# Turning the attention's probabilities by products with diagonals instead of mixing them and transposing by heads

## The chip, the cores and the metric

The kernel runs on one core of a Trainium2 chip. The metric is the device time of one launch in microseconds; the kernel before took 3126.02 us in the median of three runs (3125.41 to 3126.05). The engines are called by the profile's names: PE is TensorE's matmul side and PEld its weight loads, DVE is VectorE, ACT is ScalarE, POOL is GpSimd, SP only issues DMAs.

## The reference, cut to what matters

The program runs two blocks one after the other. The change lies in the second block, in the attention of its mixer, which is computed twice (two layers, `i` = 0 and 1). Each of four heads has two sets of queries and keys of 64 columns, and the two softmaxes are subtracted with a weight `lam`:

```python
def one_block(qblk):                       # 128 queries, 4 blocks
    s = jnp.einsum('bqhcd,bkhcd->bhcqk', qblk, k)      # c = 0, 1
    pr = jax.nn.softmax(s, axis=-1)                    # over 512 keys
    a = pr[:, :, 0] - lam * pr[:, :, 1]
    return jnp.einsum('bhqk,bkhe->bqhe', a, v)
o = rms_norm_2(o, subln_g) * (1.0 - lam_init)
...
mix = jnp.concatenate([y_hy, y_att, y_pool], axis=-1) @ w_out[i]
```

`y_hy` is a long convolution by a discrete Fourier transform, `y_pool` a pooling mixer. All of it is float32.

## The kernel before, in words

Every engine has its own instruction stream, written by a function per engine and part (`pe_...`, `act_...`, `dve_...`, `pool_...`), and the streams meet only by counted semaphores: `x.wait_ge(*y_done.at(event))`. The order on an engine is the order of the source; nothing is planned at run time. A wait at the head of an engine's stream holds all that stands behind it.

The attention of a layer is the loop `for it in range(18)` in `pe_attention2` (line 2331) and in the same loops of `act_mix` (2422), `dve_mix` (2568) and `pool_mix` (2854). In this text a turn of that loop is a **step**. Unit n = 4 * head + block, 0 to 15, is one block of 128 queries of one head. A step `it` below 16 computes the scores of unit `it` (two products, c = 0 and 1, into two of the PSUM banks 4 to 7), DVE takes the maximum of each row and negates it (`nm2`), and ACT takes the exponential, with the row sums, into `PB`, a ring of six tiles (three units). A step later DVE forms the reciprocals of the sums (`rs2`, the second one times minus `lam`).

The kernel before then mixes. POOL scales the second set (`p1`: 128x512), and DVE adds the first set times its reciprocal (`mix`, a scalar_tensor_tensor 128x512, one for each unit, into `AR`). When the four units of a head are mixed, `pe_turn2` (2388) transposes one block of 128 keys of all four (four transposes of 128x128), ACT copies the bank to `AT2` (`act_turned`, 2545), and `pe_value2` (2403) multiplies it by the values: a product of 128x128 weights and 512 columns, four of them adding up in bank 3. So step 6 + 4h + j turns key block j of head h.

After a head, `act_output` (2551) copies and squares the result, `pe_mean2` (2410) sums the squares by a product with a constant matrix, `act_mean` (2564) takes the root, `dve_output` (2722) a reciprocal of 128x512 and a product, and ACT and POOL split the result into a high and a low part for the output product (`act_put`, `pool_put`).

Around this, the same steps hold other work: two late heads of queries and keys on PE (steps 0 and 3), the forward transform (steps 1, 2, 4, 5), its terms on DVE and POOL (`dve_term`, `pool_term`, steps 3 to 15), six small DVE operations in one partition (`dve_middle`, step 11), and the four parts of the backward transform (`pe_back`, 2310; parts 0 and 1 in step 17, 2 and 3 behind the loop).

Weights come in units of eight 128x128 tiles. SP loads a unit into one of two `RAW` slots (`load_unit`, 388), ACT writes its high part (`hi_upto`, 398) and POOL its low part (`lo_upto`, 413). The two slots are held by the two units of the backward transform, which PE reads raw, until parts 1 and 3 are done; the units `wout` 0 and 1 of the output product are loaded into them after that. The output product (`pe_outputs`, 500) begins when the root of head 3 is taken and takes the eight parts of the input in `OUT_ORDER` (line 30), two output blocks at a time, each with three products.

All PE operations of the kernel stand at line 105 (matmul) or 108 (transpose), since a helper records them; DVE's mix is at 126, POOL's scaling at 123, ACT's operations at 114. In the profile an operand after the arrow is named moving operand first: `PS<-IDT,RTX` is a transpose of mixed probabilities, `PS<-SCR,BF` a product of values with 512 columns, `PS<-BF 64*128` a score, `PS<-RAW,RTX` a backward part, `PS<-SCR,MEAN` a mean. A product of plain float32 has two records, each with its own weight load; a transpose has one.

Of the kernel before, what the change touches and what calls it, by code (L numbers as in the profile page):

```python
# [29 lines left out]
OUT_ORDER = (6, 7, 2, 3, 0, 1, 4, 5)  # L30
# [200 lines left out]
def build(nc, io, out):  # L231
    ctx = ExitStack()
    with ctx:
# [1956 lines left out]
        AT2, ON, ORR = [scr(5), scr(7)], [scr(4), scr(6)], [scr(8), scr(8), scr(8), scr(1)]  # L2190
        OM = [PS[:, b, :] for b in (1, 1, 5, 6)]
        AR = [RTX[:, a + 512 * q:a + 512 * q + 512] for a, n in ((16384, 4), (10240, 2), (14336, 2)) for q in range(n)]
        PB = [uflat[:, 512 * k:512 * k + 512] for k in range(6)]

# [5 lines left out]
        QK_AT = {0: 3, 3: 7}  # L2200
        FORWARD_BANK = (1, 2, 3, 1, 2, 3, 1, 0)
# [129 lines left out]
        def pe_attention2(pe, i):  # L2331
# [7 lines left out]
            for it in range(18):  # L2339
# [11 lines left out]
                for h, j in turned_at(it):  # L2351
                    pe_turn2(pe, i, h, j)
# [12 lines left out]
                for h, j in valued_at(it):  # L2365
                    pe_value2(pe, i, h, j)
                if it in (11, 15):
                    pe_mean2(pe, i, (it - 11) // 4)
            pe_value2(pe, i, 2, 3)
            pe_back(pe, i, 2)  # L2370
            pe_turn2(pe, i, 3, 0)
            pe_turn2(pe, i, 3, 1)
            pe_back(pe, i, 3)
            pe_value2(pe, i, 3, 0)
            pe_mean2(pe, i, 2)
            pe_turn2(pe, i, 3, 2)
            pe_value2(pe, i, 3, 1)
            pe_turn2(pe, i, 3, 3)
            pe_value2(pe, i, 3, 2)
            pe_value2(pe, i, 3, 3)  # L2380
# [4 lines left out]
        def turn_bank(h, j):  # L2385
            return PS[:, 7 if h == 3 and j % 2 else 1, :]

        def pe_turn2(pe, i, h, j):
            tb = turn_bank(h, j)
            if h == j == 0:  # L2390
                pe.wait_ge(*act_done.at(("ft", i, 6)))
            elif h < 3:
                pe.wait_ge(*act_done.at(("aT", i, h, j - 1) if j else ("aT", i, h - 1, 3)))
            else:
                pe.wait_ge(*act_done.at(("aT", i, 3, j - 2) if j >= 2 else ("aT", i, 2, 3)))
            if j == 2 and h in (1, 2):
                pe.wait_ge(*act_done.at(("or", i, h - 1)))
            for q in range(4):
                pe.wait_ge(*dve_done.at(("mix", i, 4 * h + q)))
                t = pe.transpose(tb[:, q * P:q * P + P], AR[(4 * h + q) % 8][:, j * P:j * P + P], IDT[:, :])  # L2400
            t.then_inc(*pe_done.done(("aT", i, h, j)))
# [20 lines left out]
        def act_mix(act, i):  # L2422
# [45 lines left out]
            for it in range(18):  # L2468
                for h, j in turned_at(it):
                    act_turned(act, i, h, j)  # L2470
                if it < 16:
                    for c in range(2):
                        q = 2 * (it % 2) + c
                        if it >= 3:
                            act.wait_ge(*dve_done.at(("mix", i, it - 3)))
                        act.wait_ge(*dve_done.at(("nm2", i, it)))
                        act.activation(PB[(2 * it + c) % 6], PS[:, 4 + (2 * it + c) % 4, :], ACT.Exp, bias=nm2[:, q:q + 1],
                                       scale=0.125, accum_out=ss2[:, q:q + 1]).then_inc(*act_done.done(("exp2", i, it, c)))
# [6 lines left out]
                for n in FORWARD_AT.get(it, ()):  # L2485
                    act_forward(act, i, n)
                if it in (10, 14):
                    act_output(act, i, (it - 10) // 4)
                if it in (11, 15):
                    act_mean(act, i, (it - 11) // 4)  # L2490
                if it in (13, 17):
                    h = (it - 13) // 4
                    act_put(act, i, 2 + h, ON[h], dve_done.at(("y", i, 2 + h)))
            act_output(act, i, 2)
            act_turned(act, i, 3, 0)
            act_turned(act, i, 3, 1)
            act_mean(act, i, 2)
            act_turned(act, i, 3, 2)
            act_turned(act, i, 3, 3)
# [9 lines left out]
            act.wait_ge(*pe_done.at(("aT", i, 3, 3)))  # L2509
# [35 lines left out]
        def act_turned(act, i, h, j):  # L2545
            if h or j >= 2:
                act.wait_ge(*pe_done.at(("pv2", i, h, j - 2) if j >= 2 else ("pv2", i, h - 1, j + 2)))
            act.wait_ge(*pe_done.at(("aT", i, h, j)))
            act.activation(AT2[j % 2], turn_bank(h, j), ACT.Copy).then_inc(*act_done.done(("aT", i, h, j)))

        def act_output(act, i, h):
# [16 lines left out]
        def dve_mix(dve, i):  # L2568
# [68 lines left out]
            for it in range(18):  # L2637
# [9 lines left out]
                if 1 <= it <= 16:  # L2647
                    n, q = it - 1, 2 * ((it - 1) % 2)
                    dve.wait_ge(*act_done.at(("exp2", i, n, 1)))
                    if n >= 2:  # L2650
                        dve.wait_ge(*pool_done.at(("p1", i, n - 2)))
# [9 lines left out]
                if 2 <= it <= 17:  # L2661
                    n, q = it - 2, 2 * (it % 2)
                    dve.wait_ge(*pool_done.at(("p1", i, n)))
                    if n >= 8:
                        dve.wait_ge(*pe_done.at(("aT", i, n // 4 - 2, 3)))
# [4 lines left out]
                if it in (12, 16):  # L2670
                    dve_output(dve, i, (it - 12) // 4)
# [6 lines left out]
            dve_output(dve, i, 2)  # L2678
# [175 lines left out]
        def pool_mix(pool, i):  # L2854
# [28 lines left out]
            for it in range(18):  # L2883
                if 1 <= it <= 16:
                    n, q = it - 1, 2 * ((it - 1) % 2) + 1
                    p = PB[(2 * n + 1) % 6]
                    pool.wait_ge(*dve_done.at(("rs2", i, n)))
                    pool.tensor_scalar(p, p, rs2[:, q:q + 1], 1.0, ALU.mult, ALU.mult).then_inc(*pool_done.done(("p1", i, n)))
# [4 lines left out]
                if it in (13, 17):  # L2893
                    h = (it - 13) // 4
                    pool_put(pool, i, 2 + h, ON[h])
# [4 lines left out]
            for h in (2, 3):  # L2900
                pool_put(pool, i, 2 + h, ON[h % 2])
# [1016 lines left out]
```

## Time and profile before

| what | value |
|---|---|
| median of three runs | 3126.02 us |
| profiled execution | 3123.1 us |
| its span, first to last instruction | 3121.3 us |
| PE busy | 2922.6 us (94%) |
| DVE busy | 1522.6 us (49%) |
| POOL busy | 1310.3 us (42%) |
| ACT busy | 1160.0 us (37%) |
| mean granted PE clock | 0.972 |

The span is the stretch that the trace covers; the profiled execution's time has 1.8 us more. The median of the unprofiled runs lies 2.9 us above that execution. The attention's loop is short in this span: layer 0 lies about 2118 to 2226 us from the start, layer 1 about 2683 to 2790.

### The profile page before, as it was taken

What the parts mean: (1) busy time and instruction counts of PE and PEld (TensorE: products, weight loads), DVE (VectorE), ACT (ScalarE), POOL (GpSimd) and SP (SyncE); (2) the same over time, 40 slices, a digit from 0 to 9 for tenths busy, and PEclk for the clock granted to TensorE, in tenths of its full rate; (3) what the DMA queues carried; (4) which work ended last, traced back from release to release, by engine and by line L of the source; (5) the groups of instructions that cost most, each with busy time, mean ns of one, the idle gap of its engine ahead of it and who ended that gap; (6) DMA issues with size and microseconds to landing.
All of it is one profiled execution on the core that took longest, in us unless ns stands there. A gap on an engine that the chain in (4) does not pass through costs nothing.

```text
span 3121.3 us, 40174 instructions
## 1 busy us (share of the span) xinstructions
PE 2922.6 (94%) x15552; PEld 2150.9 (69%) x15552; DVE 1522.6 (49%) x2324; ACT 1160.0 (37%) x1827; POOL 1310.3 (42%) x798
## 2 busy tenths in 40 slices
PE   6999999999999999999999999998889979979997
PEld 4666557888888788888978888684564238546533
DVE  4765645563231545343341111556675655477665
ACT  4434424122111423333252222424434653453465
POOL 3644334454443435353445555457531024764200
PEclk9999999999999999999999999999999999989998
DMA  5310213444322112121123333220258932114695
GB/s 228 108 34 14 85 57 121 149 142 149 133 98 67 55 48 87 43 81 61 55 100 101 99 96 95 68 81 28 76 190 320 381 147 82 54 50 184 256 383 202
DMA packets 85884, 375.12 MB, mean 120 GB/s; under 512 B 9408, under 2 KB 11968, under 8 KB 76608
## 3 DMA queue, kind: packets, MB, share of 16 engines
q1 hardware_dynamic: 68416, 310.41, 28.5%
q10 hardware_dynamic: 12672, 45.37, 3.7%
q0 software_dynamic: 4608, 16.78, 1.4%
q8 instruction: 125, 2.05, 0.3%
q14 instruction: 63, 0.52, 0.0%
HBM read 557.07 MB, written 29.36 MB: 188 GB/s over the span
## 4 chain that ended last, share of the span: by engine, by line
PE 78%; DVE 11%; DMA 3%; ACT 3%; issue 2%; POOL 1%; SPq 0%; DVEq 0%; ACTq 0%; POOLq 0%
PE PS L105 77%; DVE SCR L120 2%; DMA ALL<-in_moe 2%; DVE SM L135 1%; PE PS L108 1%; DMA BF<-in_ada 1%; DVE SCR L132 1%; DVE SCR L126 1%; DVE SM L120 1%; DVE XF L126 1%; ACT SCR L114 1%; ACT RT L114 1%; DVE RTX L126 1%; DVE RTX L117 0%; DVE SM L123 0%
## 5 line engine op out<-in xcount | busy, mean ns | idle before, releaser
L105 PE MATMUL PS<-RT,WH 128*128 128x512 f32 (+1 forms) x5696 | 1518.5, 369 | 34.4 <-ACT SCR L114 9.4
L105 PEld LDWEIGHTS PS<-RT,WH 128*128 128x128 f32 x5696 | 1030.8, 190 | 271.2 <-issue 31.7
L120 POOL TENSOR_TENSOR WL<-RAW,WH 128x1024 fp32r<-128x1024 f32 x284 | 703.0, 2478 | 765.7 <-ACT WH L114 765.5
L105 PE MATMUL PS<-RT,WL 128*128 128x512 f32 (+1 forms) x2848 | 926.0, 366 | 0.0
L105 PEld LDWEIGHTS PS<-RT,WL 128*128 128x128 f32 x2848 | 493.2, 191 | 56.8
L114 ACT ACTIVATE WH<-RAW 128x1024 fp32r<-128x1024 f32 x284 | 298.4, 1054 | 602.4 <-PE PS L105 533.6
L120 POOL TENSOR_TENSOR RT<-SCR,RT 128x512 fp32r<-128x512 f32 (+2 forms) x174 | 222.6, 1287 | 406.3 <-ACT RT L114 314.3
L120 DVE TENSOR_TENSOR SCR<-PS,SCR 128x512 f32<-128x512 f32 (+1 forms) x106 | 58.8, 571 | 483.9 <-PE PS L105 465.9
L105 PE MATMUL PS<-ALL,SCR 128*32 x576 | 268.2, 610 | 24.4 <-DVE SCR L120 13.8
L105 PE MATMUL PS<-RTX,SCR 128*32 128x512 f32 x1152 | 268.4, 617 | 0.0
L126 DVE SCALAR_TENSOR_TENSOR XF<-PS,SM,XF 128x512 f32<-128x512 f32 x240 | 149.7, 658 | 216.3 <-PE PS L105 215.7
L114 ACT ACTIVATE SCR<-PS 128x512 f32<-128x512 f32 (+1 forms) x272 | 137.9, 527 | 245.1 <-PE PS L105 165.7
L114 ACT ACTIVATE RT<-SCR 128x512 fp32r<-128x512 f32 (+2 forms) x130 | 72.2, 572 | 356.1 <-DVE SCR L120 342.1
L117 DVE COPY RTX<-ALL 128x1024 f32 x216 | 142.8, 691 | 116.0 <-PE PS L105 94.3
L105 PEld LDWEIGHTS PS<-ALL,SCR 128*32 128x32 f32 x576 | 58.5, 112 | 190.5 <-issue 188.1
L153 POOL DMA_INDIRECT BF<-placed_out,PLACE x12 | 11.3, 945 | 364.8 <-DMA placed_out<-RTX 361.8
L105 PE MATMUL PS<-WH,RT 128*128 128x256 f32 x864 | 161.8, 283 | 0.0
L105 PE MATMUL PS<-BF 128*128 128x512 f32 (+2 forms) x324 | 140.3, 640 | 18.1 <-ACT XF L114 5.8
L105 PEld LDWEIGHTS PS<-WH,RT 128*128 128x128 f32 x864 | 137.3, 192 | 0.5
L105 PE MATMUL PS<-RAW,SCR 128*32 128x512 f32 x576 | 137.2, 597 | 0.0
L129 DVE CUSTOM_DVE_ANT_0 SCR<-BF 128x1024 f32<-128x1024 f32 x64 | 118.4, 1878 | 31.5 <-DMA BF<-in_ada 28.9
L120 DVE TENSOR_TENSOR SCR<-SCR 128x512 f32<-128x512 f32 x100 | 89.0, 890 | 88.6 <-ACT SCR L114 82.4
(238 smaller groups left out, 3639.9 us busy)
## 6 DMA issues: line engine op xcount, KB each, us to landing
ALL<-in_moe SPq DMA_DIRECT2D x100, 2048.0 KB, 8.4
ALL<-in_moe SPq DMA_DIRECT2D x100, 1024.0 KB, 14.0
RAW<-in_ff SPq DMA_DIRECT2D x132, 512.0 KB, 3.6
BF<-in_ada SPq DMA_DIRECT2D x64, 512.0 KB, 4.7
RAW<-in_ret SPq DMA_DIRECT2D x64, 512.0 KB, 3.5
RAW<-in_win SPq DMA_DIRECT2D x28, 512.0 KB, 3.5
RTX<-in_ada SPq DMA_DIRECT2D x26, 512.0 KB, 4.8
XF<-placed_in ACTq DMA_DIRECT2D x24, 512.0 KB, 8.7
```

What stands on the lines that cost most here:

```text
L105: return NOTHING if self.e is None else self.e.matmul(o, w, x, start=first, stop=last)
L108: return NOTHING if self.e is None else self.e.transpose(o, x, ident)
L114: return NOTHING if self.e is None else self.e.activation(*a, **k)
L117: return NOTHING if self.e is None else self.e.tensor_copy(*a)
L120: return NOTHING if self.e is None else self.e.tensor_tensor(*a)
L126: return NOTHING if self.e is None else self.e.scalar_tensor_tensor(*a)
L129: return NOTHING if self.e is None else self.e.tensor_tensor_reduce(*a)
L132: return NOTHING if self.e is None else self.e.reciprocal(o, x)
L135: return NOTHING if self.e is None else self.e.reduce_max(o, x, AX.X)
L153: return NOTHING if self.e is None else self.e.indirect_dma_start(*a)
```

## The change

The mix is gone, and with it POOL's scaling. POOL builds two diagonal matrices of 128x128 for each unit instead: the identity times the reciprocals of set 0 and of set 1 (`dg2`). `pe_turn2` now takes one unit: for each of four key blocks it multiplies the untouched exponentials (as weights) by diagonal 0 and then by diagonal 1, both into the same 128 columns of PSUM, so that turning, scaling and mixing happen in one accumulation. A unit's bank thus holds all four key blocks of one query block. The value product of a unit adds its four key blocks into 128 columns of bank 3.

The ring of exponentials grows from three units to five and the exponential of unit n waits for the turn of unit n - 5. Steps 6 to 9 turn two units each (0 to 7), steps 10 to 17 one each (8 to 15); a value product comes a step after its turn. The heads' outputs, means, roots and puts move to other steps, head 2's into the loop. Behind the loop only unit 15, two backward parts and head 3's mean are left. `OUT_ORDER` takes head 2 before the two hyena parts.

```diff
-OUT_ORDER = (6, 7, 2, 3, 0, 1, 4, 5)
+OUT_ORDER = (6, 7, 2, 3, 4, 0, 1, 5)
...
+        OM = [PS[:, b, :] for b in (2, 2, 2, 5)]
+        DIAG = [[RTX[:, 16384 + 128 * (2 * n + c):16512 + 128 * (2 * n + c)] for c in range(2)] for n in range(4)]
         PB = [uflat[:, 512 * k:512 * k + 512] for k in range(6)]
+        PB += [RTX[:, a + 512 * k:a + 512 * k + 512] for a in (10240, 14336) for k in range(2)]
+        def prob(n, c):
+            return PB[(2 * n + c) % 10]
...
+        OUTPUT_AT, MEAN_AT, SCALE_AT, PUT_AT = {8: 0, 10: 1, 14: 2}, {9: 0, 11: 1, 15: 2}, {10: 0, 12: 1, 16: 2}, {12: 0, 13: 1, 17: 2}
...
         def turned_at(it):
-            return [divmod(it - 6, 4)] if 6 <= it < 18 else []
+            return () if it < 6 else range(2 * (it - 6), 2 * (it - 5)) if it < 10 else (it - 2,)
         def valued_at(it):
-            return [divmod(it - 7, 4)] if 7 <= it < 18 else []
+            return turned_at(it - 1)
...
@@ pe_back @@
+            pe.wait_ge(*(act_done.at(("or", i, 2)) if c else act_done.at(("aT", i, 14))))
...
@@ pe_attention2, behind the loop @@
             pe_back(pe, i, 2)
+            pe_value2(pe, i, 15)
             pe_back(pe, i, 3)
...
             pe_mean2(pe, i, 3)
             pe.wait_ge(*act_done.at(("or", i, 3)))
             pe.wait_ge(*dve_done.at(("hread", i, 1)))
...
+        def pe_turn2(pe, i, n):
+            tb = turn_bank(n)
+            pe.wait_ge(*(act_done.at(("aT", i, n - 2)) if n >= 2 else act_done.at(("ft", i, 7 - n))))
+            pe.wait_ge(*pool_done.at(("dg2", i, n)))
+            for j in range(4):
+                for c in range(2):
+                    t = pe.matmul(tb[:, j * P:j * P + P], prob(n, c)[:, j * P:j * P + P], DIAG[n % 4][c], c == 0, c == 1)
+            t.then_inc(*pe_done.done(("aT", i, n)))
+        def pe_value2(pe, i, n):
+            h, blk = divmod(n, 4)
+            pe.wait_ge(*act_done.at(("aT", i, n)))
...
+            for j in range(4):
+                pe.wait_ge(*act_done.at(("v2", i, h // 2, j)))
+                t = pe.matmul(PS[:, 3, blk * P:blk * P + P], vv[:, j, h * P:h * P + P], AT2[n % 2][:, j * P:j * P + P], j == 0, j == 3)
...
@@ act_mix @@
-                        if it >= 3:
-                            act.wait_ge(*dve_done.at(("mix", i, it - 3)))
+                        if it >= 5:
+                            act.wait_ge(*pe_done.at(("aT", i, it - 5)))
...
             hi_upto(act, ("back", i, 2), unit_of(f"wout{i}", 0))
+            act_output(act, i, 3)
+            hi_upto(act, ("back", i, 3), unit_of(f"wout{i}", 1))
+            act_mean(act, i, 3)
             for c in range(2):
                 act_put(act, i, c, HYO[c], dve_done.at(("y", i, c)))
-            act_output(act, i, 3)
-            hi_upto(act, ("back", i, 3), unit_of(f"wout{i}", 1))
-            act_put(act, i, 4, ON[0], dve_done.at(("y", i, 4)))
-            act_mean(act, i, 3)
             act_put(act, i, 5, ON[1], dve_done.at(("y", i, 5)))
...
@@ dve_mix @@
-                if 2 <= it <= 17:
-                    dve.scalar_tensor_tensor(AR[n % 8], PB[2 * n % 6], rs2[:, q:q + 1], PB[(2 * n + 1) % 6], ALU.mult, ALU.add
-                                             ).then_inc(*dve_done.done(("mix", i, n)))
...
@@ pool_mix @@
-                    pool.tensor_scalar(p, p, rs2[:, q:q + 1], 1.0, ALU.mult, ALU.mult).then_inc(*pool_done.done(("p1", i, n)))
+                    if n >= 4:
+                        pool.wait_ge(*pe_done.at(("aT", i, n - 4)))
+                    for c in range(2):
+                        pool.tensor_scalar(DIAG[n % 4][c], IDT[:, :], rs2[:, q + c:q + c + 1], 1.0, ALU.mult, ALU.mult).then_inc(
+                            *pool_done.done(("dg2", i, n)))
```

## Rows read from the trace of the kernel before

**Rows 1.** the page's chain that ended last, share of the span

```profile
PE 78%; DVE 11%; DMA 3%; ACT 3%; issue 2%; POOL 1%; SPq 0%; DVEq 0%; ACTq 0%; POOLq 0%
```

**Rows 2.** stretches: us; PE, PEld, DVE, ACT, POOL busy (instructions); PE clock, DMA share, GB/s

```profile
2156.00:2226.00 70.00, 52.22 (x177) 24.46 (x176) 57.80 (x83) 40.15 (x82) 45.90 (x42) 0.88 0.10 30
...
2170.00:2179.00 9.00, 5.75 (x15) 2.44 (x14) 8.01 (x14) 4.77 (x12) 7.98 (x8) 0.62 0.00 0
...
2188.00:2199.00 11.00, 6.63 (x15) 2.25 (x16) 9.46 (x14) 6.34 (x16) 8.10 (x9) 0.71 0.01 2
```

**Rows 3.** PE's timeline, layers 0 and 1: start, us, operation, count, [idle before]

```profile
2155.94 1.13 PE L105 MATMUL PS<-BF 64*128 64x512 f32 x4
2159.04 0.66 PE L108 MATMUL PS<-IDT,RTX 128*128 128x128 f32 x4
2194.64 0.48 PE L108 MATMUL PS<-IDT,RTX 128*128 128x128 f32 x1 [4.25 <-DVE RTX L126]
...
2205.77 3.62 PE L105 MATMUL PS<-RAW,RTX 128*128 128x256 f32 x16
2209.22 1.88 PE L105 MATMUL PS<-SCR,BF 128*128 128x512 f32 x4
2213.54 1.89 PE L105 MATMUL PS<-RAW,RTX 128*128 128x256 f32 x8
2226.02 1.22 PE L105 MATMUL PS<-RT,WH 128*128 128x512 f32 x2 [1.66 <-ACT SCR L114]
...
2719.81 1.13 PE L105 MATMUL PS<-BF 64*128 64x512 f32 x4
2789.91 1.22 PE L105 MATMUL PS<-RT,WH 128*128 128x512 f32 x2 [2.14 <-ACT SCR L114]
```

**Rows 4.** PE's timeline before the attention: short products of other parts

```profile
2027.39 1.05 PE L105 MATMUL PS<-SM,SCR 128*128 128x1 f32 x8
...
2069.55 0.28 PE L105 MATMUL PS<-WL,RT 128*128 128x256 f32 x1
...
2069.91 0.28 PE L105 MATMUL PS<-WL,RT 128*128 128x256 f32 x1
```

**Rows 5.** weight loads by form: count, us busy, mean ns

```profile
L105 PEld LDWEIGHTS PS<-RAW,RTX 128*128 128x128 f32 x64 | 11.8, 190 | 2.3 <-issue 1.0
```

**Rows 6.** DVE's timeline, layer 0

```profile
2180.24 0.41 DVE L120 TENSOR_TENSOR RTX<-SM 1x256 f32<-1x256 f32 x1
2183.84 0.73 DVE L126 SCALAR_TENSOR_TENSOR RTX<-XF,SM 128x512 f32<-128x512 f32 x1
2186.95 3.34 DVE L132 RECIPROCAL SCR<-SCR 128x512 f32<-128x512 f32 x1
2191.00 1.22 DVE L135 TENSOR_REDUCE SM<-PS 128x2 f32<-128x1024 f32 x1
2192.72 0.16 DVE L120 TENSOR_TENSOR SM<-SM 128x1 f32<-128x1 f32 x1
2192.80 0.69 DVE L120 TENSOR_TENSOR VLX<-BF 128x512 f32<-128x512 f32 x1
2193.40 1.18 DVE L126 SCALAR_TENSOR_TENSOR RTX<-XF,SM 128x512 f32<-128x512 f32 x1
```

**Rows 7.** POOL's groups by form: count, us busy, mean ns

```profile
L123 POOL TENSOR_SCALAR XF<-XF,SM 128x512 f32<-128x512 f32 x32 | 34.2, 1068 | 49.1 <-DVE SM L120 48.4
L120 POOL TENSOR_TENSOR BF<-BF,IDT 128x128 f32<-128x128 f32 x4 | 1.9, 462 | 20.1 <-ACT BF L114 20.1
```

**Rows 8.** DMA issues, 2205 to 2222: KB each, us to landing

```profile
RAW<-in_wout SPq DMA_DIRECT2D x2, 512.0 KB, 3.4
```

**Rows 9.** ACT's timeline, layer 0

```profile
2185.99 1.28 ACT L114 ACT_TABLE_LOAD   x1 [1.85 <-DVE SM L123]
2222.61 1.04 ACT L114 ACTIVATE WH<-RAW 128x1024 fp32r<-128x1024 f32 x1
2225.30 0.67 ACT L114 ACTIVATE SCR<-PS,SM 128x512 f32<-128x512 f32 x1
```

More of the change, by code:

```diff
@@ L2189, in build @@
         HYO = [k2[:, 2, :], k2[:, 3, :]]
-        AT2, ON, ORR = [scr(5), scr(7)], [scr(4), scr(6)], [scr(8), scr(8), scr(8), scr(1)]
-        OM = [PS[:, b, :] for b in (1, 1, 5, 6)]
-        AR = [RTX[:, a + 512 * q:a + 512 * q + 512] for a, n in ((16384, 4), (10240, 2), (14336, 2)) for q in range(n)]
+        AT2, ON, ORR = [scr(5), scr(7)], [scr(4), scr(6)], [scr(8), RTX[:, 17408:17920], scr(8), RTX[:, 17920:18432]]
+        OM = [PS[:, b, :] for b in (2, 2, 2, 5)]
+        DIAG = [[RTX[:, 16384 + 128 * (2 * n + c):16512 + 128 * (2 * n + c)] for c in range(2)] for n in range(4)]
         PB = [uflat[:, 512 * k:512 * k + 512] for k in range(6)]
+        PB += [RTX[:, a + 512 * k:a + 512 * k + 512] for a in (10240, 14336) for k in range(2)]
+        def prob(n, c):
+            return PB[(2 * n + c) % 10]
         FORWARD_AT = {1: (0, 1), 2: (2, 3), 4: (4, 5), 5: (6, 7)}
@@ L2350, in pe_attention2 @@
                                   k2[64 * c:64 * c + 64, h, :], True, True).then_inc(*pe_done.done(("s2", i, it, c)))
-                for h, j in turned_at(it):
-                    pe_turn2(pe, i, h, j)
+                for n in turned_at(it):
+                    pe_turn2(pe, i, n)
                 if it == 0:
@@ L2364, in pe_attention2 @@
                     pe_back(pe, i, 1)
[L2365 to L2369, printed above, removed]
+                for n in valued_at(it):
+                    pe_value2(pe, i, n)
+                if it in MEAN_AT:
+                    pe_mean2(pe, i, MEAN_AT[it])
             pe_back(pe, i, 2)
-            pe_turn2(pe, i, 3, 0)
-            pe_turn2(pe, i, 3, 1)
+            pe_value2(pe, i, 15)
             pe_back(pe, i, 3)
[L2374 to L2380, printed above, removed]
             pe_mean2(pe, i, 3)
@@ L2383, in pe_attention2 @@
             pe.wait_ge(*dve_done.at(("hread", i, 1)))
[L2385 to L2401, printed above, removed]
@@ L2468, in act_mix @@
             for it in range(18):
-                for h, j in turned_at(it):
-                    act_turned(act, i, h, j)
+                for n in turned_at(it):
+                    act_turned(act, i, n)
+                for n in FORWARD_AT.get(it, ()) if it == 5 else ():
+                    act_forward(act, i, n)
                 if it < 16:
@@ L2484, in act_mix @@
                     act_rot(act, i, QK_AT[it], PS[:, 0, :])
[L2485 removed]
+                for n in FORWARD_AT.get(it, ()) if it < 5 else ():
                     act_forward(act, i, n)
[L2487 to L2499, printed above, removed]
+                if it in OUTPUT_AT:
+                    act_output(act, i, OUTPUT_AT[it])
+                if it in MEAN_AT:
+                    act_mean(act, i, MEAN_AT[it])
+                if it in PUT_AT:
+                    h = PUT_AT[it]
+                    act_put(act, i, 2 + h, ON[h % 2], dve_done.at(("y", i, 2 + h)))
             hi_upto(act, ("back", i, 2), unit_of(f"wout{i}", 0))
+            act_output(act, i, 3)
+            hi_upto(act, ("back", i, 3), unit_of(f"wout{i}", 1))
+            act_mean(act, i, 3)
             for c in range(2):
                 act_put(act, i, c, HYO[c], dve_done.at(("y", i, c)))
[L2503 to L2506 removed]
             act_put(act, i, 5, ON[1], dve_done.at(("y", i, 5)))
             act.dma_start(LTB, io["c_m"]).then_inc(*const_in["c_m"].done(("c_m", i), by=16))
[L2509 removed]
+            act.wait_ge(*pe_done.at(("aT", i, 15)))
             for z in range(2):
@@ L2543, in act_rot, with act_turned @@
             act.activation(rot_set(m)[0], x, ACT.Copy).then_inc(*act_done.done(("qk", i, m)))
[L2545 to L2549, printed above, removed]
+        def act_turned(act, i, n):
+            if n >= 2:
+                act.wait_ge(*pe_done.at(("pv2", i, n - 2)))
+            act.wait_ge(*pe_done.at(("aT", i, n)))
+            act.activation(AT2[n % 2], turn_bank(n), ACT.Copy).then_inc(*act_done.done(("aT", i, n)))
         def act_output(act, i, h):
@@ L2650, in dve_mix @@
                     if n >= 2:
-                        dve.wait_ge(*pool_done.at(("p1", i, n - 2)))
+                        dve.wait_ge(*pool_done.at(("dg2", i, n - 2)))
                     own()
@@ L2892, in pool_mix @@
                     pool_term(pool, i, *MERGED_AT[it])
-                if it in (13, 17):
-                    h = (it - 13) // 4
-                    pool_put(pool, i, 2 + h, ON[h])
+                if it in PUT_AT:
+                    pool.wait_ge(*dve_done.at(("middle", i)))
+                    pool_put(pool, i, 2 + PUT_AT[it], ON[PUT_AT[it] % 2])
             lo_upto(pool, ("back", i, 2), unit_of(f"wout{i}", 0))
@@ L2899, in pool_mix @@
             lo_upto(pool, ("back", i, 3), unit_of(f"wout{i}", 1))
-            for h in (2, 3):
-                pool_put(pool, i, 2 + h, ON[h % 2])
+            pool_put(pool, i, 5, ON[1])
             for m in range(8):
```

33 lines of the change are left out of this document (11 added, 22 removed).

## The prediction

> **What bounds the kernel now.** I read the chain that ended last first: PE holds 78% of it [rows 1], so nothing is gained or lost that doesn't reach PE's stream. Next the stretch of the changed loop in each layer. In layer 0 it runs from the scores of step 6 (2155.94) to the first output product (2226.02), 70.1 us; in layer 1 from 2719.81 to 2789.91, 70.1 us too [rows 3]. I work one layer out and double it. In these 70 us PE is busy for 52.2 and idle for 17.8, while DVE is busy for 57.8 [rows 2]: DVE's list, not PE's, sets the pace of steps 6 to 15. PE's timeline shows where: the longest wait is 4.25 us, for a mix that stood behind a reciprocal of 3.34 us on DVE [rows 3, 6]. The reader is also to see that the clock fell around such waits, to 0.62 and 0.71 in the two stretches that hold the long ones [rows 2]; records that follow a wait are stretched. Steps 0 to 5 turn nothing, and the change leaves PE's list there as it was; there I expect no difference, though DVE and POOL have less to do.
>
> **The price of one record.** A turn was four transposes: 0.66 us, about 0.27 of it the tail of the last, so 0.13 each and 0.5 in all [rows 3]. It becomes eight float32 products of 128 columns, two records each: 16 records, each with another weight load. No row shows this form, so I bound it. From below: a float32 record with 256 columns comes every 0.216 us (sixteen in 3.62, less the last's 0.38) [rows 3]; half of that is 0.108. A product with a single column, weights changing, comes every 0.114 (eight in 1.05, less 0.25) [rows 4]. From above: the weight load itself lasts 0.19 [rows 5], if nothing of it hides. The nearest row is a one-pass product of 256 columns with changing weights, which asks the array for as many columns in all as two passes of 128: three records from 2069.55 to 2069.91, 0.12 each [rows 4]. I take 0.12. A turn is then 16 x 0.12 = 1.92 us. A unit's value product is eight records, 0.96, where a product of 512 columns had two at 0.43 (four in 1.88, less 0.59), 0.86 [rows 3].
>
> The one-column row says that a load costs about 0.11 even with nothing to stream. The Trainium skill says the same from the other side ("TensorE: Matmul & The Clock Gate", LDWEIGHTS): a load takes its columns over 1.2 GHz, 107 ns for 128, and the section on weight-path modes excludes float32 from the fast load, which speaks against many short products. By that rule alone a turn would be 1.71 and the sum some 3.4 us a layer lower; no row here shows the load alone at that price.
>
> **PE's steps.** Scores are 1.06 us (2155.94 to the next record), a mean 0.9 (two records at 0.43), a backward part 1.73 (eight at 0.216) [rows 3]. Time runs from 2155.94.
> Step 6, two turns: 1.06 + 3.84 = 4.9. Steps 7 and 8, two turns and two values: 1.06 + 3.84 + 1.92 = 6.8 each. Step 9, with mean 0: 7.7. Together 26.3. The exponential's new wait for a turn (unit n for n - 5) lies behind the same step's turns, one step before the scores that reuse its bank, so PE is not held by it; ACT has two exponentials and two copies against 6.8 us. POOL's diagonals wait for the turn four units back; its terms stand behind them, and DVE's next terms behind those, but that turn is at least a step old when they are due. The backward parts' new waits ask for ACT's root of head 2 and the copy of unit 14, both of the steps before. Step 10: 4.9, to 31.2. Step 11: 4.8, to 36.0. Step 12: 3.9, to 39.9.
>
> **DVE's list.** It loses 16 mixes of 0.73 to 1.18 us [rows 6], some 15 us, but keeps what made the long waits. A step from the maximum to `rs2` is 1.9 (2191.00 to 2192.88), a term 0.7, a scaled output 4.05 (2186.95 to 2191.00), the small middle operations 3.6 (2180.24 to 2183.84) [rows 6]. Step 10's maximum starts at 26.3 + 1.06 + 0.5 = 27.9; with term and output 0 DVE is through at 34.5; step 11 with a term and the middle at 40.7; step 12's `rs2` for unit 11 stands at 42.6. POOL's two diagonals cost between 2 x 0.27 (a quarter of 1.07, the 128x512 form) and 2 x 0.46 (a 128x128 form) [rows 7]; I take 0.7. So turn 11 can start at 43.4, PE is there at 41.0: a wait of 2.4. Step 13 ends at 46.3. Output 1 holds DVE to 46.7, `rs2` of unit 12 comes at 48.6, its diagonals at 49.3; PE has been waiting since 47.4: another 1.9. Step 14 ends at 52.2. After that DVE is ahead. Step 15: 4.8, step 16 (no scores): 2.9, step 17 with two backward parts: 1.92 + 3.46 + 0.96 = 6.3. Behind the loop: part 2, value 15, part 3, 1.73 + 0.96 + 1.73 = 4.4. Part 3 ends at 70.6. Before, it ended at 2215.27 (2213.54 + 1.73), 59.3 [rows 3].
>
> **The tail.** On ACT the root of head 3 stands behind the high part of `wout` 1. That unit's slot comes free only when part 3 is done. Its load lands 3.4 us after its issue [rows 8], the issue takes 0.2, the high part 1.04, the root 0.67 [rows 9], with 0.1 of hand-over: the output product starts 5.4 us after part 3, at 76.0. Before, part 3 came 10.8 us ahead of the output product, and head 3's turns hid the load. What is late next would be head 3's scaled output (4.05 on DVE, then ACT and POOL); it is the last of eight parts in two interleaved blocks, which leaves it 14 triples of products, so I cost it at nothing. If that cover is gone, a few us come on top. The new order puts head 2, scaled since step 16, ahead of the hyena parts and costs nothing either. The ACT queue's three DMAs at the end stand behind the last put as before; SP's order is unchanged, and only `wout` 0 and 1 land later.
>
> The new start is 76.0 against 70.1: 5.9 us later. The clock may fall in the two waits: the first loss is swallowed by the second wait, the second would stretch a turn of 1.9 us to twice its time; I take half, 1.0. So 6.9 a layer, 13.8 for two. The size is plausible from PE alone: its idle time was 17.8 us, while the turns add 16 x 1.42 = 22.7 and the values 16 x 0.10 = 1.6, so that even with no wait left little could be won. On the profiled execution of 3123.1 us this gives 3136.9; the median of the runs stood 2.9 above that execution, so **3140 us**.
>
> **The rivals.**
> First, the load of `wout` 1 is not what the root waits for (it lands early, or a chain on ACT hides it). Then value 15, copy and square, mean and root set the start, some 2.0 us after part 3: 3.4 a layer less, 3133. For it: the before shows no wait for this load. Against it: there it had 7 us to spare.
> Second, the weight load of 0.19 is not hidden beside the product [rows 5]: a turn 3.04, a value 1.52. Steps 6 to 9 grow by 8 x 1.12 + 6 x 0.56 = 12.3; step 10 by 2.2 and each later step by 1.7, of which the waits in steps 13 and 14 swallow some; part 3 ends some 22 us later: 3184. Against it are both rows of 0.114 and 0.12.
> Third, on the other side: short records cost less than I take. 176 records lie ahead of step 10, 104 behind the wait of step 14, 280 that count. It decides from 6.9 / 280 = 0.025 less, at 0.095 a record: below that the kernel isn't slower. If a product of 128 columns took one record in place of two, 16.8 a layer would go: 3106. For it: the transpose of that size has one. Against it: the sixteen records of two backward parts are eight products.
> The Trainium skill (the same page, Back-to-back issue gap) gives about 81 ns a product in a stream of loads and products of 128 columns; by that figure, as an estimate, 280 x 0.039 = 10.9 a layer would go, 3118. The 0.108 of the rows speaks against it.
> Fourth, the clock falls at each wait, and POOL's diagonals come late behind its terms: 3 to 7 a layer on top, 3146 to 3154.
>
> **How the numbers follow.** Forecast 0.58, its own range 3134 to 3147; first rival 0.14, second 0.10, third 0.07, fourth 0.11. A measurement of this kernel tells 0.2%, 6 us, from no change. Faster by more than that needs the third rival or several small errors together: 0.09. Within it, 3120 to 3132, lies the first rival together with records of 0.108 (3140 - 6.8 - 6.7): 0.11. Slower: 0.80. The range leaves the second and the third out: 3123 to 3165.
>
> **What would show it.** The turn's 16 records between 1.7 and 2.1 us, at a clock of 1.0 in steps 6 to 9 and with next to no PE idle there; step 10's scores near 26 us after step 6's; waits of about 2 us on POOL's diagonals in steps 13 and 14; part 3's end near 71; 5 to 6 us without PE work ahead of the output product, ended by ACT's root right behind a `wout` high part that waited for its DMA; DVE well under 50 us busy in the stretch. Wrong would be a turn of under 1.5 us or over 2.5, an output product that starts within 2.5 us of part 3, or a change of either layer outside these stretches.

## The result, and the profile after

The changed kernel took 3136.85 us in the median of six runs (3135.92 to 3142.28) beside 3126.01 for the kernel before: a ratio of 1.0039 on record, 95% interval 1.0027 to 1.0051 (the two medians alone give 1.0035). It is slower, by 10.8 us between the medians; the forecast was 13.8 on the profiled execution and 3140 for the median. The profiled execution took 3136.07 us (span 3134.2), 13.0 more than that of before.

PE's timeline of the changed kernel, layer 0 and then layer 1 (start, us, operation, count, idle before with its releaser), answers to [rows 3]:

```profile
2156.70 1.13 PE L105 MATMUL PS<-BF 64*128 64x512 f32 x4
2157.76 3.84 PE L105 MATMUL PS<-RTX,XF 128*128 128x128 f32 x32
...
2182.23 1.13 PE L105 MATMUL PS<-BF 64*128 64x512 f32 x4
...
2193.73 2.05 PE L105 MATMUL PS<-RTX,XF 128*128 128x128 f32 x16 [0.42 <-POOL RTX L123]
...
2198.36 2.05 PE L105 MATMUL PS<-RTX,XF 128*128 128x128 f32 x16 [0.63 <-POOL RTX L123]
...
2204.80 2.87 PE L105 MATMUL PS<-RTX,XF 128*128 128x128 f32 x16 [2.44 <-POOL RTX L123]
2207.46 1.91 PE L105 MATMUL PS<-SCR,BF 128*128 128x128 f32 x8
...
2225.72 1.89 PE L105 MATMUL PS<-RAW,RTX 128*128 128x256 f32 x8
2228.02 1.13 PE L105 MATMUL PS<-RTX,MEAN 128*128 128x512 f32 x2 [0.41 <-ACT RTX L114]
2232.61 0.79 PE L105 MATMUL PS<-RT,WH 128*128 128x512 f32 x2 [3.46 <-ACT RTX L114]
...
2725.94 1.13 PE L105 MATMUL PS<-BF 64*128 64x512 f32 x4
...
2774.03 2.05 PE L105 MATMUL PS<-RTX,XF 128*128 128x128 f32 x16 [2.42 <-POOL RTX L123]
2775.92 1.06 PE L105 MATMUL PS<-SCR,BF 128*128 128x128 f32 x8
...
2793.30 1.89 PE L105 MATMUL PS<-RAW,RTX 128*128 128x256 f32 x8
2796.06 1.13 PE L105 MATMUL PS<-RTX,MEAN 128*128 128x512 f32 x2 [0.87 <-ACT RTX L114]
2800.40 1.22 PE L105 MATMUL PS<-RT,WH 128*128 128x512 f32 x2 [3.21 <-ACT RTX L114]
```

Step 6's scores stand at 2156.70 and 2725.94, the output product begins at 2232.61 and 2800.40: the stretch takes 75.9 and 74.5 us, where it took 70.1. The reader is to see four things. Two turns are 32 records in 3.84 us, one every 0.115. Step 10's scores (2182.23) come 25.5 us after step 6's. The waits for POOL's diagonals are 0.42, 0.63 and 2.44 us. Part 3 of the backward transform ends 70.7 us after step 6's scores in layer 0 (2225.72 + 1.73) and 69.1 in layer 1, and the output product starts 5.2 and 5.4 us behind it, 3.46 and 3.21 of these in a wait for ACT.

PE's waits for POOL's diagonals in the stretch of layer 0 (sum, count, longest):

```profile
PE PS L105 <- POOL RTX L123: 3.5, 3, 2.4
```

The windows of the same kernel (length, then busy us of PE, PEld, DVE, ACT, POOL with instructions, granted clock, DMA share, GB/s), beside [rows 2]:

```profile
2156.70:2232.80 76.10, 68.64 (x466) 55.55 (x466) 43.80 (x70) 42.50 (x84) 40.03 (x51) 0.98 0.09 28
...
2156.70:2182.20 25.50, 25.50 (x195) 21.38 (x194) 11.49 (x22) 11.85 (x28) 15.70 (x21) 1.00 0.07 21
2202.30:2209.30 7.00, 4.57 (x26) 4.28 (x24) 3.56 (x9) 3.50 (x9) 6.03 (x9) 0.76 0.01 2
...
2770.50:2777.00 6.50, 4.08 (x31) 3.12 (x30) 4.58 (x10) 2.78 (x7) 5.62 (x7) 1.00 0.00 0
```

Steps 6 to 9 in the kernel before, for the second of these rows:

```profile
2155.94:2168.04 12.10, 10.29 (x39) 4.11 (x38) 11.59 (x19) 6.46 (x18) 11.42 (x12) 1.00 0.15 43
```

In steps 6 to 9 (the second row) PE is busy for all of its 25.50 us at a clock of 1.00; DVE is busy for 11.5 of them, where it was busy for 11.6 of 12.1 before. So PE's records set these steps now, and DVE no longer does. Over the stretch DVE fell from 57.8 to 43.8 us. The clock fell after the same wait of 2.4 us in layer 0 (0.76, a mean of stretches at 2.4 and at 1.2 GHz) and not in layer 1 (1.00, 2.4 GHz throughout): in layer 0 the turn behind it took 2.87 us against 2.05, and the value 1.91 against 1.06, which is the whole difference of the layers at part 3.

What ends the wait of 2.44 us, and what the tail waits for, is read from three timelines of layer 0 (columns as above). DVE's:

```profile
2197.41 3.35 DVE L132 RECIPROCAL RTX<-RTX 128x512 f32<-128x512 f32 x1
2200.79 0.94 DVE L126 SCALAR_TENSOR_TENSOR SCR<-SCR,SM,RTX 128x512 f32<-128x512 f32 x1
2201.66 1.21 DVE L135 TENSOR_REDUCE SM<-PS 128x2 f32<-128x1024 f32 x1
...
2203.40 0.16 DVE L120 TENSOR_TENSOR SM<-SM 128x1 f32<-128x1 f32 x1
```

POOL's timeline at the same place, with the two diagonals of a unit in each row:

```profile
2197.59 0.72 POOL L123 TENSOR_SCALAR RTX<-IDT,SM 128x128 f32<-128x128 f32 x2 [2.51 <-DVE SM L120]
...
2203.66 1.09 POOL L123 TENSOR_SCALAR RTX<-IDT,SM 128x128 f32<-128x128 f32 x2 [0.81 <-DVE SM L120]
```

ACT's timeline in the tail:

```profile
2230.92 1.06 ACT L114 ACTIVATE WH<-RAW 128x1024 fp32r<-128x1024 f32 x1 [2.95 <-DMA RAW<-in_wout]
2231.88 0.67 ACT L114 ACTIVATE RTX<-PS,SM 128x512 f32<-128x512 f32 x1
```

DVE's reciprocal for head 1 (2197.41) and the product behind it end at 2201.7; only then come unit 13's maximum and unit 12's reciprocals (2203.40). POOL idles 0.81 us for them, and its diagonals begin at 2203.66. In the tail the high part of `wout` 1 waits 2.95 us for its DMA, and the root (2231.88) stands right behind it.

Outside the two stretches the profiled execution differs by 2.7 us (step 6 of layer 0 0.8 later, the part between the layers 0.5 shorter, the part behind layer 1 2.4 longer). The start of step 6 tells nothing: in the runs below it lies anywhere from 2153.5 to 2162.8, with the same code in front of it. The 2.4 us behind layer 1 can be placed. From the output product's first record to a wait of 2.54 us for DVE that follows it in every kernel, the changed kernel takes 61.6 us in layer 0 and 64.5 in layer 1 (before: 61.9 and 61.5):

```profile
2232.61:2294.22 61.61, 55.87 (x221) 41.62 (x221) 38.96 (x37) 18.61 (x25) 28.75 (x13) 0.97 0.49 178
2800.40:2864.85 64.45, 58.71 (x220) 43.17 (x221) 40.79 (x37) 18.61 (x25) 28.88 (x13) 0.92 0.49 181
```

PE is busy for 2.8 us more in layer 1, at a clock of 0.92 against 0.97. It doesn't come again: the five kernels below that leave the tail as it is take 61.6 to 62.8 us for this part, in either layer, so the edit can't be blamed for it.

### The profile page after: what moved, and what is told of

Same layout as the page of the kernel before. It is cut to its first block, busy times and chain, and to the rows that moved or that the text cites. A ratio compares the mean times of both kernels' runs of the same rounds, so it can differ in the third digit from the quotient of the medians.

```text
span 3134.2 us, 41332 instructions
## 1 busy us (share of the span) xinstructions
PE 2961.1 (94%) x16128; PEld 2214.0 (71%) x16128; DVE 1493.7 (48%) x2292; ACT 1164.1 (37%) x1831; POOL 1303.7 (42%) x830
## 4 chain that ended last, share of the span: by engine, by line
PE 80%; DVE 10%; DMA 4%; ACT 3%; issue 2%; POOL 1%; SPq 0%; DVEq 0%; POOLq 0%; ACTq 0%
PE PS L105 79%; DVE SCR L120 2%; DMA ALL<-in_moe 2%; DMA BF<-in_ada 1%; DVE SM L120 1%; PE PS L108 1%; DVE XF L126 1%; DVE SM L135 1%; DVE SCR L132 1%; DVE SCR L126 1%; ACT RT L114 1%; ACT SCR L114 1%; DVE BF L132 1%; DVE RTX L117 1%; ACT BF L114 0%
## 5 line engine op out<-in xcount | busy, mean ns | idle before, releaser
L105 PE MATMUL PS<-ALL,SCR 128*32 x576 | 268.3, 610 | 24.5 <-DVE SCR L120 13.8
L114 ACT ACTIVATE RT<-SCR 128x512 fp32r<-128x512 f32 (+2 forms) x130 | 72.2, 572 | 354.6 <-DVE SCR L120 342.2
L105 PE MATMUL PS<-BF 128*128 128x512 f32 (+2 forms) x324 | 132.6, 616 | 10.6 <-DMA BF<-in_c 4.7
L135 DVE TENSOR_REDUCE SM<-PS 128x2 f32<-128x1024 f32 (+3 forms) x84 | 94.0, 1120 | 100.6 <-PE PS L105 100.2
```

The source lines that it names most:

```text
L105: return NOTHING if self.e is None else self.e.matmul(o, w, x, start=first, stop=last)
L114: return NOTHING if self.e is None else self.e.activation(*a, **k)
L135: return NOTHING if self.e is None else self.e.reduce_max(o, x, AX.X)
```

## The experiments

All start from the changed kernel. The stretch is read from one profile each, where it repeats within some 0.1 us between kernels that share a part, as long as the clock is the same (part 3 of layer 1 comes at 64.9 and at 63.6 in two kernels that share all ahead of it); the whole time is a median of 5 to 10 runs beside the kernel before on the same chip. In this table all but the last column are us after step 6's scores, layer 0 / layer 1.

| kernel | step 10's scores | part 3 ends | output product | ratio to before (95%) |
|---|---|---|---|---|
| before | 12.1 / 12.1 | 59.3 / 59.4 | 70.1 / 70.1 | 1 |
| changed | 25.5 / 25.5 | 70.7 / 69.1 | 75.9 / 74.5 | 1.0039 (1.0027 to 1.0051) |
| root first | 25.5 / 25.5 | 70.7 / 69.1 | 73.0 / 72.1 | 1.0029 (1.0015 to 1.0043) |
| root and low part first | 25.5 / 25.5 | 70.7 / 69.1 | 73.1 / 72.2 | 1.0013 (0.9997 to 1.0028) |
| head 1's output later | 25.5 / 25.5 | 70.5 / 70.2 | 75.6 / 75.6 | 1.0037 (1.0023 to 1.0051) |
| ... and the puts behind | 25.5 / 25.5 | 69.3 / 69.3 | 74.6 / 74.6 | 1.0046 (1.0030 to 1.0062) |
| one diagonal | 19.1 / 19.1 | 63.5 / 62.3 | 68.7 / 67.8 | not read |
| two reciprocals out | 25.5 / 25.5 | 66.8 / 66.8 | 71.9 / 72.3 | not read |
| seven units mixed | 18.4 / 18.4 | 63.6 / 64.9 | 68.7 / 70.3 | 1.0002 (0.9989 to 1.0014) |
| ... with the tail | 18.4 / 18.4 | 63.6 / 63.6 | 66.0 / 66.1 | 0.9985 (0.9974 to 0.9996) |
| all three | 18.4 / 18.4 | 62.2 / 62.2 | 64.6 / 64.8 | 0.9981 (0.9968 to 0.9994) |

**The root ahead of the load.**

```diff
             act_output(act, i, 3)
-            hi_upto(act, ("back", i, 3), unit_of(f"wout{i}", 1))
             act_mean(act, i, 3)
+            hi_upto(act, ("back", i, 3), unit_of(f"wout{i}", 1))
```

> One swap on ACT: the root of head 3 ahead of the high part of wout 1. In the changed kernel the output product starts 5.2 and 5.4 us after backward part 3, and ACT's root stands behind a high part that waited 2.95 us for its DMA. My theory, that the load holds the root: the start comes 2.5 us after part 3 (mean 1, root 0.7, and DVE's two reads of the backward parts, 1.4), but then the low part of wout 1, which POOL writes behind two puts and which is needed by the ninth triple of products, is late by 0.5 to 1 us, so 1 to 2 us a layer are kept: 3133 to 3135 in all. Rival, the load is not what holds it: the start stays at 5.2 to 5.4 us after part 3 and the time at 3137.

The output product started 2.3 and 3.0 us after part 3. So the load did hold the root, and the first rival of the prediction falls. But PE then waited behind the eighth triple. PE's timeline of that kernel, layer 0, and the window of the output product's first 4.2 us:

```profile
2232.76 0.74 PE L105 MATMUL PS<-RT,WH 128*128 128x512 f32 x2 [0.78 <-ACT RTX L114]
...
2240.62 0.70 PE L105 MATMUL PS<-RT,WH 128*128 128x512 f32 x2 [2.09 <-POOL WL L120]
...
2232.70:2236.90 4.20, 4.14 (x18) 3.41 (x19) 4.13 (x5) 2.10 (x4) 1.28 (x2) 1.00 0.57 179
```

The same window in the changed kernel:

```profile
2232.60:2236.80 4.20, 4.19 (x11) 3.35 (x12) 4.17 (x2) 0.99 (x2) 3.65 (x3) 0.59 0.03 8
```

and POOL's, of the same stretch:

```profile
2235.62 2.55 POOL L120 TENSOR_TENSOR RT<-BF,RT 128x512 fp32r<-128x512 f32 x2 [3.53 <-ACT RT L114]
2238.13 2.35 POOL L120 TENSOR_TENSOR WL<-RAW,WH 128x1024 fp32r<-128x1024 f32 x1
```

POOL writes the low part of `wout` 1 at 2238.13, behind two puts, and PE waits 2.09 us for it (1.61 in layer 1): more than the 0.5 to 1 that I expected. About 0.8 us a layer of the 2.4 to 2.9 is kept by that count. A second gain, which nothing I wrote foresaw, comes on top: behind a wait of 0.78 us in place of 3.46 the clock stays up, so that PE takes 18 records in the product's first 4.2 us where it took 11. Up to the wait of 2.54 us for DVE the product takes 60.3 us in either layer without the wait for the low part, against the 61.6 of the changed kernel's layer 0: 1.3 us more. The median fell to 3135.96, which can't be told from the changed kernel's.

**The low part first as well.**

```diff
+            lo_upto(pool, ("back", i, 3), unit_of(f"wout{i}", 1))
             for c in range(2):
                 pool_put(pool, i, c, HYO[c])
-            lo_upto(pool, ("back", i, 3), unit_of(f"wout{i}", 1))
             pool_put(pool, i, 5, ON[1])
```

> The same swap on ACT, and on POOL the low part of wout 1 ahead of the puts of the two hyena parts. If POOL's order is what takes back a part of the first swap: no wait at the ninth triple, 2.6 us a layer kept, 3131 to 3132 in all. If the low part was no limit: the same as with the first swap alone.

The wait at the ninth triple is gone and the start stays: POOL's order was what took the first swap's gain back. A shorter one, of 0.97 us for a later low part, came in layer 0. With 2.8 and 2.3 us a layer at the product's start, and the 1.3 us of the clock, the median is 3129.95. PE's timeline of that kernel, layer 0:

```profile
2229.92 0.73 PE L105 MATMUL PS<-RT,WH 128*128 128x512 f32 x2 [0.78 <-ACT RTX L114]
...
2242.07 0.70 PE L105 MATMUL PS<-RT,WH 128*128 128x512 f32 x2 [0.97 <-POOL WL L120]
```

and POOL's, of the same stretch:

```profile
2232.22 2.40 POOL L120 TENSOR_TENSOR WL<-RAW,WH 128x1024 fp32r<-128x1024 f32 x1 [2.97 <-ACT WH L114]
2234.58 2.99 POOL L120 TENSOR_TENSOR RT<-BF,RT 128x512 fp32r<-128x512 f32 x2
```

**Head 1's output later.**

```diff
-... SCALE_AT, PUT_AT = ... {10: 0, 12: 1, 16: 2}, {12: 0, 13: 1, 17: 2}
+... SCALE_AT, PUT_AT = ... {10: 0, 14: 1, 16: 2}, {12: 0, 15: 1, 17: 2}
```

> Head 1's scaled output (a reciprocal of 3.35 us and a product, 4.1 us of DVE) moves from step 12 to step 14, where DVE idles 4.25 us, and its puts from step 13 to 15. Theory, that DVE's list sets PE's waits in steps 12 to 14: the wait of 2.4 us for unit 12's diagonals goes, with it the slow records behind it in layer 0, and at most 0.5 us comes back ahead of unit 14: 2 us less in layer 1, 3 to 4 in layer 0, 3131 in all. Rival, the wait only moves to the unit behind: within 0.5 us a layer of the changed kernel, 3136 to 3137.

A miss. The wait of 2.44 became 1.30 for unit 12, and 1.83 us (2.08 in layer 1) came back for unit 15, in layer 0 also 0.47 for unit 14, so that layer 1 is even 1.1 us longer. PE's timeline of layer 1:

```profile
2774.53 2.05 PE L105 MATMUL PS<-RTX,XF 128*128 128x128 f32 x16 [1.31 <-POOL RTX L123]
...
2787.10 2.05 PE L105 MATMUL PS<-RTX,XF 128*128 128x128 f32 x16 [2.08 <-POOL RTX L123]
```

and POOL's, of the same stretch:

```profile
2785.08 1.26 POOL L120 TENSOR_TENSOR RT<-SCR,RT 128x512 fp32r<-128x512 f32 x1 [0.20 <-PE PS L105]
2786.33 0.72 POOL L123 TENSOR_SCALAR RTX<-IDT,SM 128x128 f32<-128x128 f32 x2
```

Unit 15's diagonals (2786.33) stood behind the put of head 1 (2785.08), which the edit had moved ahead of them. So DVE's list isn't the only one: POOL's holds the diagonals too.

**The puts behind the diagonals.**

```diff
-... {10: 0, 12: 1, 16: 2}, {12: 0, 13: 1, 17: 2}
+... {10: 0, 14: 1, 16: 2}, {13: 0, 16: 1, 17: 2}
```

> Head 1's scaled output in step 14, as in the run that moved it, but the puts of heads 0 and 1 in steps 13 and 16, where POOL has them behind the diagonals of units 12 and 15. Theory, that in that run the waits of 1.3 us (unit 12) and 1.8 to 2.1 us (unit 15) were POOL's puts ahead of the diagonals: both shrink to 0.6 us or less, part 3 ends 68 us after the scores of step 6 in both layers (69.1 and 70.8 in the changed kernel), 3132 to 3134 in all. Rival, DVE's and POOL's terms alone give these waits: the stretch stays within 0.5 us of the changed kernel's and the time at 3137.

Half a miss. Unit 12's wait is gone and unit 15's is 0.63, as expected of the puts, but unit 14 now waits 1.69 us for DVE, where head 1's output has come to stand. The sum of the waits is 3.4 against 3.5 in the changed kernel. Part 3 comes at 69.3 in both layers: 1.4 us better in layer 0, where the clock no longer falls, 0.2 worse in layer 1. The whole time shows no gain (3136.06).

**Two reciprocals out.**

```diff
+            if h >= 2:
                 dve.reciprocal(ORR[h], ORR[h]).then_inc(*dve_done.done())
                 dve.wait_ge(*dve_done.now())
```

> The reciprocals of heads 0 and 1 (3.35 us each on DVE, steps 10 and 12) are left out of the changed kernel, and those heads are multiplied by the root; all else stays. Only the stretch from step 6's scores to backward part 3 is read. Theory, that DVE's list between steps 10 and 13 gives PE's waits for the diagonals of units 10, 11 and 12 (0.43, 0.63, 2.44 us): they sum to less than 0.6 us, step 15's scores come 46 to 46.5 us after step 6's where the wait slowed nothing (49.1 to 49.2 by the sum of the steps in the changed kernel), part 3 at 65.5 to 66.5 in both layers. Rival, POOL's terms ahead of the diagonals hold them as well, as in the run that moved head 1's output: waits of 1.5 us or more remain, part 3 at 67.5 or later.

Between the two theories. The waits for units 10 and 11 are gone, unit 12's falls to 1.29 us in layer 0 and 1.28 in layer 1, and part 3 comes at 66.8. My figure for step 15's scores was off: they come at 48.7, and in the changed kernel's layer 1, where nothing was slowed, at 51.0, not at the 49.1 to 49.2 that I had summed. PE's one wait that is left, in its timeline of layer 0:

```profile
2204.36 2.05 PE L105 MATMUL PS<-RTX,XF 128*128 128x128 f32 x16 [1.29 <-POOL RTX L123]
```

and POOL's, of the same stretch:

```profile
2201.82 1.79 POOL L120 TENSOR_TENSOR RT<-SCR,RT 128x512 fp32r<-128x512 f32 x1
2203.59 0.72 POOL L123 TENSOR_SCALAR RTX<-IDT,SM 128x128 f32<-128x128 f32 x2
```

DVE had unit 12's reciprocals at 2201.87; POOL was in head 0's put (2201.82, 1.79 us) until 2203.6. Of the 3.5 us of waits 2.2 went with DVE's two reciprocals; the 1.3 left are POOL's put, behind its terms. In the changed kernel that put doesn't end the wait, since POOL itself idles 0.81 us for DVE there: it is a second limit close under the first.

**One diagonal in place of two.**

```diff
-                for c in range(2):
-                    t = pe.matmul(..., prob(n, c)[...], DIAG[n % 4][c], c == 0, c == 1)
+                t = pe.matmul(..., prob(n, 0)[...], DIAG[n % 4][0], True, True)
```

> The second set of probabilities is left out of the turns: four products by one diagonal for each unit in place of eight by two, 8 records for 16; all waits, both diagonals and both exponentials stay. Theory, that PE's records set steps 6 to 9 and the steps behind unit 12: 8 x 0.115 = 0.92 us a turn, so 7.4 us less by step 10, then waits as DVE's list gives them, then 3.7 us less behind unit 12: 11 us a layer, 3115 in all, under the kernel before. Rival, that DVE's list or ACT's copies set the pace and the records are covered: less than 3 us a layer, above 3131.

Only the stretch is read: what the attention gives decides which experts the later tokens go to, and in this run and the one above the part behind layer 1 took 347.9 and 344.3 us against 333.8 (whole times: a median of 3132.81, and one execution of 3150.38). That this is the reason was not tried.

The stretch lost 7.2 and 6.7 us, between the 11 of the theory and the 3 of the rival. Steps 6 to 9 lost 6.4 of them, near the 7.4 of eight turns with half the records. Behind step 10 next to nothing was gained: from step 10's scores to part 3 it is 44.5 and 43.2 us, in the changed kernel 45.2 and 43.6. PE's timeline of layer 0 shows why:

```profile
2189.05 1.13 PE L105 MATMUL PS<-SCR,BF 128*128 128x128 f32 x8 [0.98 <-ACT SCR L114]
...
2193.42 1.16 PE L105 MATMUL PS<-RTX,XF 128*128 128x128 f32 x8 [1.32 <-POOL RTX L123]
...
2198.05 1.16 PE L105 MATMUL PS<-RTX,XF 128*128 128x128 f32 x8 [1.52 <-POOL RTX L123]
...
2204.50 2.07 PE L105 MATMUL PS<-RTX,XF 128*128 128x128 f32 x8 [3.34 <-POOL RTX L123]
2206.37 1.91 PE L105 MATMUL PS<-SCR,BF 128*128 128x128 f32 x8
...
2216.67 1.16 PE L105 MATMUL PS<-RTX,XF 128*128 128x128 f32 x8 [1.50 <-POOL RTX L123]
```

The waits for the diagonals are 7.7 us where they were 3.5. What PE saves from step 10 on (7.4 us by its records) goes there, into a wait of 1.0 us for ACT, and into records at the lower clock behind the wait of 3.34 us (the turn 2.07 where others take 1.16), some 1.0 to 1.6 us more than in the changed kernel. The stretch, 68.7 and 67.8, is 1.4 and 2.3 us under that of before. So in this loop the records decide on the sign, as the prediction's break-even point had it, but they do it ahead of step 10 alone; I had counted the 104 behind the wait of step 14 too.

**Seven units mixed as before.**

```diff
 def pe_turn2(pe, i, n):
+    if n < 7:
+        pe.wait_ge(*dve_done.at(("mix", i, n)))
+        for j in range(4):
+            t = pe.transpose(tb[:, j * P:j * P + P], prob(n, 0)[:, j * P:j * P + P], IDT[:, :])
+        ...
+        return
...
@@ dve_mix
+    if 2 <= it < 7 + 2:
+        ...
+        dve.scalar_tensor_tensor(prob(n, 0), prob(n, 0), rs2[:, q:q + 1], prob(n, 1), ALU.mult, ALU.add)
...
@@ pool_mix
+    if n < 7:
+        pool.tensor_scalar(prob(n, 1), prob(n, 1), rs2[:, q + 1:q + 2], 1.0, ALU.mult, ALU.mult)
...
+    for c in range(2) if n >= 7 else ():
```

> Units 0 to 6 go back to the old way of mixing (POOL scales set 1 by 128x512, DVE mixes in step n + 2), then four transposes a unit; units 7 to 15 stay products with diagonals. Theory, that the loss of the changed kernel is the product records of steps 6 to 9, where DVE has time: 7 x (1.84 - 0.5) = 9.4 us less for PE, of which DVE's list with the mixes takes back 1 to 2: step 10's scores 17 to 18 us after those of step 6 (25.5), part 3 at 62 (70), 3121 in all, under the kernel before. Rival, that steps 6 to 9 are then held by DVE as in the kernel before, and what is won there comes back as waits for unit 8 and on: part 3 above 67, 3132 or more.

Step 10's scores came at 18.4, 7.1 us earlier, and the rest of the list is as in the changed kernel. Part 3 ended at 63.6 and 64.9, where I had 62: PE's waits for ACT and DVE in steps 7 and 8 took 1.5 us, and behind the wait for unit 12 the clock fell in both layers, in layer 1 for longer. The median, 3125.71, is level with the kernel before. The turns of unit 12, layer 0 and layer 1:

```profile
2199.53 2.68 PE L105 MATMUL PS<-RTX,XF 128*128 128x128 f32 x16 [2.45 <-POOL RTX L123]
...
2768.01 3.79 PE L105 MATMUL PS<-RTX,XF 128*128 128x128 f32 x16 [2.45 <-POOL RTX L123]
```

**With the tail, and all three.**

> The same, and the tail as in the run with the root and the low part first. The two don't share a cause, so their gains add: the output product 2.3 to 3 us after part 3 in place of 5.2 to 5.4, some 65 us after step 6's scores against 70.1 before the change, 3116 in all. If the gains overlap (the low parts or the loads late), the output product starts or stalls later and the time stays near 3121.

> All three: seven units mixed, root and low part first, head 1's output later with the puts behind the diagonals. If the three causes add: 1 to 2 us a layer below the run without the last, the output product 63 to 64 us after step 6's scores, 3112 to 3114. If DVE, with the mixes gone late into step 10, has no time left in steps 12 to 14, no gain over the run without it: 3116.

At the start of the output product the gains add. With the tail it starts at 66.0 and 66.1, where I had 65; the median is 3120.53, where I had 3116. With the third edit it starts at 64.6 and 64.8, 1.4 and 1.3 us a layer less, where I had 63 to 64, and the median is 3118.09, where I had 3112 to 3114. A part of that is lost behind the start: PE waits 0.59 and 0.70 us for a low part in layer 0 of the two kernels, and 1.54 and 1.66 in layer 1. Layer 1 of the first of them:

```profile
2797.50 0.70 PE L105 MATMUL PS<-RT,WH 128*128 128x512 f32 x2 [1.54 <-POOL WL L120]
```

Both kernels come out under the kernel before, by 0.15 and 0.19%; the last two aren't told apart by their times, only by the stretch. Without the new tail the seven mixed units are level with the kernel before, and whether a new order of the tail would help the kernel before as well was not tried.

## Why the prediction was right

- **PE's records set the price.** I took 0.12 a record; it is 0.115 (32 in 3.84 us less 0.27). A turn costs 1.84, not 1.92, a unit's value, eight records, 0.90, not 0.96. Steps 6 to 9 took 25.5 us against 26.3. The nearest row had been the one-column product (0.114).
- **DVE's list.** Waits of 2.4 and 1.9 in steps 13 and 14 were forecast; 0.42, 0.63 and 2.44 came in steps 12, 13 and 14. The sum, 3.5, is 0.8 less than mine, and the long wait came a step later. DVE ended it, as forecast. What I had at nothing is POOL's put: with the two reciprocals out it still held unit 12's diagonals for 1.3 us.
- **Part 3 and the tail.** Part 3 ended at 70.7 and 69.1 (70.6). That layer 0 meets the figure is luck: its records and waits were cheaper than I had them, and the clock, which the 70.6 left out, took the difference back. The output product followed 5.2 and 5.4 us later (5.4), for the reason given: the run with the root first took it away. The 0.2 us for the issue in that sum stands in no row; from part 3's end to the start of the high part it took 3.5 and 3.7 us, where 3.6 had been counted.
- **The clock.** I allowed 1.0 a layer. Ahead of part 3 it cost 1.6 in layer 0 and nothing in layer 1. I had no term for the clock behind the wait for the root, which slows the product's first triples by some 1.3 us; the kernel before has that too, so it cancels.
- **The sum.** 5.8 and 4.4 us a layer came out, where 6.9 each had been forecast: the smaller record price is 0.8 of the difference, the smaller waits 0.8, and in layer 1 the clock 1.0. On the profiled execution 3136.9 had been forecast and 3136.07 came; that this is nearer than the layers are is luck again, since 2.4 of the 13.0 us that came lie behind layer 1. Of the 3140 for the median 2.9 was the distance of the kernel before's median from its profiled execution; here that distance was 0.8.
- **The rivals.** The first (load) fell by the swap. The second (0.19 a record) fell with the 0.115. The third (cheaper records) fell by the same number: a float32 product of 128 columns takes two records, 0.23 us. Its break-even asked too little, since the records behind step 10 hardly count: with 176 in place of 280 it lies, as an estimate, at 6.9 / 176 = 0.039 less a record, not 0.025. Of the fourth, late work of POOL ahead of the diagonals is real, but it is a put and not only the terms.
- **The Trainium skill's figures.** 107 ns for 128 columns (the Trainium skill, "TensorE: Matmul & The Clock Gate", LDWEIGHTS) stands 8 ns under the 0.115 here, so these records leave room for such a load. That the load is their price is not shown: half of a record of 256 columns, 0.108, is as near. The 81 ns a product of the Trainium skill ("TensorE: Matmul & The Clock Gate", Back-to-back issue gap) doesn't hold for these products, which took 0.23 us. The prediction had set the 81 ns against a record, not a product; it holds for neither.

## What to carry to other kernels

Before work moves from a vector engine to TensorE, count records, not products: a float32 product of 128 columns with weights of its own cost 0.23 us here, and a transpose of the same block 0.13. Ask in which steps the relieved engine would be the bound under the new order: with two units a step DVE had time ahead of step 10, and giving seven units back to it took 7.1 us a layer off these steps, which made the kernel level with the one before; only with the tail in a new order as well did it come under both. When a tail is shortened, look at what had been loading behind it: head 3's turns had hidden a load of 3.4 us, and in the engines' lists a root stood behind that load and a low part behind two puts.

## What the runs showed of the hardware that I had not expected

- The clock after a wait does not follow from the wait's length alone: behind the same wait of 2.4 us it fell in layer 0 (0.76 in that stretch) and stayed in layer 1 (1.00). With seven units mixed the turn behind a wait of 2.45 us took 2.68 us in layer 0 and 3.79 in layer 1, where it takes 2.05 at a clock of 1.00.
- POOL's two diagonals took 0.72 us where DVE was idle, in a reciprocal or in a reduction, 1.09 where one tensor_tensor of DVE overlapped them by 0.5 us, and 1.6 to 1.75 where such operations, the six small ones among them, overlapped them by 1.1 us or more. This holds for all 32 pairs of the changed kernel; no run tried it apart. The 64 diagonals averaged 516 ns each, so a 128x128 form costs a half of the 1068 ns of the 128x512 form, not a quarter.

The diagonals as one group of the changed kernel (busy us, mean ns of one | idle just before them, and what ended it), which answers to [rows 7]:

```profile
L123 POOL TENSOR_SCALAR RTX<-IDT,SM 128x128 f32<-128x128 f32 x64 | 32.3, 516 | 71.3 <-DVE SM L120 66.3 <-PE PS L105 4.7
```
